# A gated delta-rule layer on 8 cores: relay of the inverse's base blocks by one DMA each way, spread by a masked multiplication

## The chip, the cores and the metric

One Trainium2 chip; the same program runs on all 8 cores at once. A core has TensorE (PE in the profile, its weight loads PEld), VectorE (DVE), ScalarE (ACT), GpSimd (POOL) and SyncE (SP), which in this kernel issues nearly all DMAs. The metric is the time on the device of the slowest core, in microseconds. There is no traffic between the cores: each takes one half of one of the four sequences.

## The reference, cut to what matters

One layer: adaptive norm, an input projection, a short convolution path, a gated delta rule with four heads, an output projection, and a gated feed-forward part. What the change touches is the delta rule, in particular the triangular system that each chunk solves:

```
k_beta = k * beta[..., None]
lower = where(strict, einsum('bhncd,bhnsd->bhncs', k_beta, k) * decay, 0.0)
tri = lower + eye(CHUNK)
rhs = concatenate([v * beta[..., None], k_beta * exp(g)[..., None]], -1)
sol = triangular_solve(tri, rhs, left_side=True, lower=True, unit_diagonal=True)
...
def step(state, inp):
    v_new = u_c - einsum('bhck,bhkv->bhcv', w_c, state)
    o_c = einsum('bhck,bhkv->bhcv', q_c, state) + einsum('bhcs,bhsv->bhcv', attn_c, v_new)
    state = state * exp(gl_c)[..., None, None] + einsum('bhck,bhcv->bhkv', k_c, v_new)
```

The kernel uses chunks of 128 tokens, which gives the same result.

## The kernel before, in words

A core goes through 16 blocks of 512 tokens: 8 that come before its own half (`nblk_pre`; only the state of the delta rule is needed of them) and 8 of its own (`full(b)`), for which the whole layer is computed. Each block has four chunks c of 128 tokens with four heads, so 16 matrices of 128x128 to invert. `M[:, c, :]` holds the four lower triangles of a chunk side by side (128x512 bf16), `T` will hold the inverses and `Q` their transposes.

The inverse is made in two parts. The 16x16 blocks on the diagonals, 8 for each matrix and 128 for a block of tokens, are inverted one to a partition by small VectorE instructions (`lane`, in five steps, tiles `lane_m`, `lane_z`, `lane_t`). Three levels of merging then double the size to 128: at each, TensorE multiplies M by T (`merge_y`, L708), VectorE masks the product (L1449), TensorE multiplies twice more (`merge_t`, L719 and L726), and ScalarE and VectorE bring the results back to T and Q.

Between the layout of M and one block to a partition there is a relay through DRAM, all of it issued by SyncE:
- `decay` (L948): as soon as VectorE has written `M[:, c, :]`, it is stored in `m_dr`, 128 rows of 1 KB, four times a block.
- `lane_in` (L957): eight DMAs gather the blocks on the diagonals, 16 partitions and 256 pieces of 32 B each, into `lane_m`.
- `lane_out` (L965): the 128 inverted blocks, `lane_t`, go to `lane_dr`.
- `lane_T` (L971): eight DMAs of 256 pieces of 32 B put them on the diagonals of T (shown in the profile as `arena<-lane_dr`, since T is a part of the tile `arena`). Everything else in T has to be zero: GpSimd clears T once at the start, and VectorE clears each chunk of it after its last `merge_y` (L1452, event `T0_dve`).

When they have landed (`T_in`), TensorE's first `merge_y` (level 4) may start, and VectorE's `base` step transposes T into Q (L1443).

The order of the steps is written out once (`order()`) and each engine's program goes through it; `weave` mixes lists of steps evenly. The inversion of a block runs beside the projections of the next one in the first half, and beside the feed-forward part of the block before in the second (`ffn_g`, `ffn_u`, the matmuls at L576). `base` comes first of the merge steps of a chunk, and the four chunks follow each other three steps apart. Events (`Ev`) are semaphores: `tick` counts up, `at` is what is waited for.

## Time and profile before

| | |
|---|---|
| median of 2 runs | 2718.64 us (2702.05 to 2735.24) |
| the profiled execution's own time | 2712.53 us |
| its span on the slowest core, 4 | 2711.4 us |
| spans of the 8 cores | 2669.2 to 2711.4 us |
| mean granted TensorE clock, core 4 | 0.934 |
| busy: TensorE, VectorE, ScalarE | 87%, 49%, 36% of the span |
| packets under 512 B | 80944 of 361171 |

The span runs from the first to the last instruction of a core; 1.1 us of the time lie outside. All rows are of core 4. The share of an engine is an average over stages with different limits. A row of the timeline gives start, duration, engine, line and tiles, and in brackets how long the engine stood idle before it and what ended that.

### The profile page before, as it was taken

The page shows a single profiled execution, that of the slowest core. Times are in us where ns is not written, and L with a number is a line of the kernel's source. Part 1 is how long each engine was busy: PE and PEld are TensorE (multiplying, and loading weights), DVE is VectorE, ACT ScalarE, POOL GpSimd, SP SyncE. Part 2 cuts the span into 40 slices and gives each one's busy share as a digit, 9 for nine tenths or more (in the row PEclk, how much of TensorE's full clock was granted, in tenths as well). Part 3 has the DMA queues.
Part 4 walks back from the last instruction along what each step waited for, and adds up shares of the span by engine and source line. Part 5 has one row for each costly group of instructions (what it writes and reads, how often), then busy time and mean ns, then how long its engine had stood idle before and what let it go on. Part 6 is the DMA issues. An engine that isn't in the chain of part 4 may idle for free.

```text
span 2711.4 us, 49166 instructions; the slowest of 8 cores (2669.2 to 2711.4 us)
## 1 busy us (share of the span) xinstructions
PE 2366.7 (87%) x15796; PEld 1288.8 (48%) x16040; DVE 1324.0 (49%) x2785; ACT 981.9 (36%) x1661; POOL 284.3 (10%) x573
## 2 busy tenths in 40 slices
PE   4779777767686899999999999999999999999888
PEld 1435444444553554454545445454544545454443
DVE  1125565666655634634553562564355256445512
ACT  1423543345543352253235225323522532441221
POOL 2200110101001110111011010101101010110100
PEclk9778889878797899999999999999999999999999
DMA  8844677565432325364452545445254544525544
GB/s 195 173 102 113 147 178 174 141 142 141 140 101 58 110 88 157 115 189 130 154 171 88 157 131 173 139 145 188 85 170 139 164 137 137 187 73 153 167 126 131
DMA packets 361171, 380.29 MB, mean 140 GB/s; under 512 B 80944, under 2 KB 314672, under 8 KB 360928
## 3 DMA queue, kind: packets, MB, share of 16 engines
q1 hardware_dynamic: 350688, 355.78, 43.1%
q0 software_dynamic: 10240, 21.35, 6.2%
q8 instruction: 142, 2.33, 0.4%
q14 instruction: 101, 0.83, 0.1%
HBM read 364.35 MB, written 52.95 MB: 154 GB/s over the span
## 4 chain that ended last, share of the span: by engine, by line
PE 68%; DVE 8%; DMA 8%; issue 7%; SPq 3%; ACT 3%; POOL 1%; DVEq 0%; ACTq 0%; POOLq 0%
PE ps L576 29%; PE ps L851 10%; PE ps L822 4%; PE ps L582 4%; PE ps L555 4%; PE ps L617 3%; SPq L971 2%; PE ps L708 1%; DMA arena<-b_bc 1%; PE ps L565 1%; DMA ring<-w_ada 1%; DMA arena<-w_down 1%; PE ps L628 1%; PE ps L726 1%; DMA arena<-lane_dr 1%
## 5 line engine op out<-in xcount | busy, mean ns | idle before, releaser
L576 PE MATMUL ps<-arena,ring 128*128 128x512 bf16 x2746 | 624.9, 380 | 5.2 <-DVE arena L1248 1.5
L576 PE MATMUL ps<-h1T,ring 128*128 128x512 bf16 (+1 forms) x1817 | 426.9, 384 | 21.1 <-DVE h1T L1248 10.8
L576 PEld LDWEIGHTS ps<-arena,ring 128*128 128x128 bf16 x2816 | 269.7, 98 | 301.7 <-issue 3.8
L851 PE MATMUL ps<-ring,arena 128*128 128x512 bf16 x1363 | 333.8, 390 | 2.2 <-issue 0.2
L576 PEld LDWEIGHTS ps<-h1T,ring 128*128 128x128 bf16 x1888 | 182.0, 102 | 213.7 <-issue 51.7
L1787 ACT ACTIVATE arena<-ps 128x512 f32<-128x512 f32 x176 | 104.3, 597 | 429.5 <-PE ps L576 429.5
L1565 DVE TENSOR_TENSOR arena<-ps,arena 128x512 bf16<-128x512 f32 x176 | 121.3, 689 | 226.8 <-PE ps L576 211.9
L851 PEld LDWEIGHTS ps<-ring,arena 128*128 128x128 bf16 x1408 | 135.0, 100 | 143.8 <-issue 15.8
L1449 DVE TENSOR_TENSOR arena<-ps,cmb 128x512 bf16<-128x512 f32 x192 | 131.5, 686 | 99.0 <-PE ps L708 97.7
L1026 POOL TENSOR_TENSOR st<-st,prm 128x1 f32<-128x1 f32 (+2 forms) x192 | 163.6, 852 | 28.7 <-POOL st L1080 0.8
L555 PE MATMUL ps<-ring,arena 128*128 128x512 f32 x224 | 109.8, 648 | 39.8 <-DMA ring<-w_ada 39.4
L708 PE MATMUL ps<-arena 128*128 128x128 bf16 x768 | 83.3, 237 | 63.8 <-DMA arena<-lane_dr 45.8
L1647 ACT ACTIVATE arena<-ps 128x512 bf16<-128x512 f32 (+1 forms) x82 | 48.1, 587 | 234.4 <-PE ps L576 234.4
L1260 DVE CAST arena<-ps 128x512 bf16<-128x512 f32 (+1 forms) x82 | 55.4, 676 | 151.9 <-PE ps L576 151.6
L582 PE MATMUL ps<-ring,h1T 128*128 128x512 bf16 x487 | 117.4, 383 | 1.9 <-issue 0.5
L822 PE MATMUL ps<-ring,arena 128*128 128x512 bf16 x496 | 112.5, 383 | 3.7 <-ACT arena L1777 2.4
L708 PEld LDWEIGHTS ps<-arena 128*128 128x128 bf16 x768 | 63.2, 106 | 110.5 <-issue 86.5
L1080 POOL TENSOR_SCALAR st<-st 128x1 f32<-128x1 f32 x96 | 21.2, 221 | 865.7 <-ACT xsb L1617 865.0
L1738 ACT ACTIVATE arena<-arena 128x512 bf16<-128x512 f32 x64 | 40.3, 629 | 178.4 <-DVE arena L1497 178.4
L617 PE MATMUL ps<-arena,diagq 128*128 128x512 bf16 x367 | 99.3, 395 | 6.0 <-ACT arena L1652 2.8
L1617 ACT ACTIVATE xsb<-xin 128x1024 bf16<-128x1024 f32 x64 | 67.1, 1049 | 84.9 <-DMA xin<-x_pre 75.4
L726 PE MATMUL ps<-arena 128*128 128x128 bf16 x768 | 80.3, 232 | 16.1 <-DVE arena L1484 9.6
(203 smaller groups left out, 3428.8 us busy)
## 6 DMA issues: line engine op xcount, KB each, us to landing
ring<-wgu_bf SPq DMA_DIRECT2D x80, 1024.0 KB, 7.3
ring<-win_bf SPq DMA_DIRECT2D x59, 1024.0 KB, 6.6
ring<-wdn_bf SPq DMA_DIRECT2D x32, 1024.0 KB, 6.4
xin<-x_own SPq DMA_DIRECT2D x48, 512.0 KB, 5.7
ring<-w_ada SPq DMA_DIRECT2D x10, 2048.0 KB, 11.0
xin<-x_pre SPq DMA_DIRECT2D x32, 512.0 KB, 7.7
ring<-wout_bf SPq DMA_DIRECT2D x16, 1024.0 KB, 13.1
out<-arena SPq DMA_DIRECT2D x32, 512.0 KB, 3.2
```

The source lines that it names most:

```text
L555: mm = pe.matmul(t[:], lhsT=crep[:, kc, :], rhs=src[:, kc, :], start=(kc == 0), stop=(kc == 7))
L576: mm = pe.matmul(t[:, 0:n], lhsT=wt[:, kc, j * P:(j + 1) * P], rhs=hT[:, kc, c0:TB], start=(kc == 0), stop=(kc == 7))
L582: mm = pe.matmul(t[:], lhsT=h1T[:, kc, c * P:(c + 1) * P], rhs=wt[:, kc, :], start=(kc == 0), stop=(kc == 7))
L617: mm = pe.matmul(bank[:], lhsT=diagq[:, cc, tap, :], rhs=qkvp[:, cc, 5 + tap:5 + tap + TB], start=(tap == 0), stop=(tap == 3))
L708: mm = pe.matmul(hs(t, h), lhsT=c4(M[set_of(b)], c)[:, h, :], rhs=c4(T, c)[:, h, :], start=not add, stop=not add or h == 3)
L726: mm = pe.matmul(hs(t, h), lhsT=c4(W, c)[:, h, :], rhs=c4(Q, c)[:, h, :], start=True, stop=True)
L822: mm = pe.matmul(t[:], lhsT=mixT[:, kc, tt * P:(tt + 1) * P], rhs=rtile(("o", b, hf))[:, kc, :], start=(kc == 0), stop=(kc == 7))
L851: mm = pe.matmul(psk(("fd", b, hf, tt))[:], lhsT=actT[:, J, tt * P:(tt + 1) * P], rhs=rtile(("d", b, hf, G))[:, j, :], start=(J == 0), sto ...
L1026: pool.tensor_tensor(out=ap, in0=ap, in1=bass.AP(half.tensor, half.offset, [list(half.ap[0]), [0, n]]), op=ALU.pow).then_inc(*done)
L1449: dve.tensor_tensor(out=c4(W, c), in0=ps3(("y", b, c, lvl)), in1=bch(cmb[:, lvl - 4, :]), op=ALU.mult).then_inc(*W_dve.tick(b, c, lvl))
L1565: dve.tensor_tensor(out=actT[:, J, :], in0=psk(("fu", b, J))[:], in1=sl[:, J % 2, :], op=ALU.mult).then_inc(*fa_dve.tick(b, J))
L1787: act.activation(out=sl[:, J % 2, :], in_=psk(("fg", b, J))[:], func=AF.Silu).then_inc(*fs_act.tick(b, J))
```

## The change: what it does

- `m_dr` becomes 16 matrices of 128x128 in a row, with a pitch of 16512 elements (`LP_`). The stores of `decay` write rows of 256 B, 512 for each store. With this pitch the 128 blocks on the diagonals have one constant step of 2064 elements between them, so **one** DMA with 128x16 pieces gathers them. A partition now holds another block than before; the lane steps are the same.
- The way back is **one** DMA into a new tile `base16`, 128 partitions x 16 matrices x 16 columns: partition p has row p of the block on the diagonal of each of the 16 matrices, packed.
- VectorE's `base` step now writes `T[:, c, :]` whole: the 16 columns of each matrix are repeated eight times and multiplied by a new mask (slice 5 of `cmask`, one where row and column lie in the same block of 16). The event `T16_dve` tells of it. The transposition waits for it, and so does TensorE's `merge_y` of level 4, which waited for `T_in` before.
- The clearing of T goes, on GpSimd at the start and on VectorE after each last `merge_y`; `lane_T` waits for `T16_dve` of the block before where it waited for `T0_dve`.

```diff
-    M_dr = [nc.dram_tensor("m_dr%d" % i, [P, 2048], BF, kind="Internal").ap() for i in range(2)]
+    LP_ = P * P + P
+    M_dr = [nc.dram_tensor("m_dr%d" % i, [16, LP_], BF, kind="Internal").ap() for i in range(2)]
...
+        base16 = carve(128, BF, 16)
...
-                pe.wait_ge(*(T_ev(b, c, lvl - 1) if lvl > 4 else T_in.at(b)))
+                pe.wait_ge(*(T_ev(b, c, lvl - 1) if lvl > 4 else T16_dve.at(b, c)))
...
-                sp.dma_start(out=M_dr[b % 2][:, c * 512:(c + 1) * 512], in_=M[set_of(b)][:, c, :]).then_inc(*m_out.dma(b, c))
+                dst = M_dr[b % 2]
+                sp.dma_start(out=bass.AP(dst.tensor, dst.offset + 4 * c * LP_, [[P, P], [LP_, 4], [1, P]]),
+                             in_=c4(M[set_of(b)], c)).then_inc(*m_out.dma(b, c))
...
-                for k in range(8):
-                    sp.dma_start(out=lane_M[16 * k:16 * k + 16, :].rearrange("p (a b) -> p a b", a=16),
-                                 in_=bass.AP(src.tensor, src.offset + k * (16 * 2048 + 16), [[P, 16], [2048, 16], [1, 16]])
-                                 ).then_inc(*m_in.dma(b))
+                sp.dma_start(out=lane_M[:].rearrange("p (a b) -> p a b", a=16),
+                             in_=bass.AP(src.tensor, src.offset, [[16 * P + 16, P], [P, 16], [1, 16]])).then_inc(*m_in.dma(b))
...
-                sp.wait_ge(*(T0_dve.at(b - 1, 3) if b else setup_pool.at("T")))
-                for k in range(8):
-                    sp.dma_start(out=T[16 * k:16 * k + 16, :, :].rearrange("p a (b c) -> p (a b) c", b=4)[:, :, 16 * k:16 * k + 16],
-                                 in_=bass.AP(lane_dr.tensor, lane_dr.offset + k * 16 * 256, [[16, 16], [256, 16], [1, 16]])
-                                 ).then_inc(*T_in.dma(b))
+                if b:
+                    sp.wait_ge(*T16_dve.at(b - 1, 3))
+                sp.dma_start(out=base16[:], in_=bass.AP(lane_dr.tensor, lane_dr.offset, [[16, P], [2048, 16], [1, 16]])
+                             ).then_inc(*T_in.dma(b))
...
-                pool.memset(T[:], 0.0).then_inc(*setup_pool.tick("T"))
...
             def base(b, c):
                 dve.wait_ge(*T_in.at(b))
+                if b == 0 and c == 0:
+                    dve.wait_ge(*cmb_in.at())
+                blocks = base16[:, 4 * c:4 * c + 4, :]
+                mask = cmb[:, 5, :]
+                dve.tensor_tensor(out=T[:, c, :].rearrange("p (a b c) -> p a b c", a=4, b=8),
+                                  in0=bass.AP(blocks.tensor, blocks.offset, [list(blocks.ap[0]), [16, 4], [0, 8], [1, 16]]),
+                                  in1=bass.AP(mask.tensor, mask.offset, [list(mask.ap[0]), [0, 4], [16, 8], [1, 16]]),
+                                  op=ALU.mult).then_inc(*T16_dve.tick(b, c))
                 if b:
                     dve.wait_ge(*v_mm.at(b - 1, c))
+                dve.wait_ge(*T16_dve.at(b, c))
                 dve.transpose(out=Q[:, c, :], in_=T[:, c, :]).then_inc(*Q0_dve.tick(b, c))
...
-                if lvl == 6:
-                    dve.memset(T[:, c, :], 0.0).then_inc(*T0_dve.tick(b, c))
...
+    ms.append((r // 16 == c // 16).astype(np.float32))
```

SyncE's queue at the relay of the first block, before (`w_ada` are weights of the modulation, `x_pre` the input):

```order
L948 DMA m_dr<-arena 128x512 [waits s_brow_in,s_M_dve]
L948 DMA m_dr<-arena 128x512 [waits s_M_dve] x3
L957 DMA lane_m<-m_dr 16x16x16 [waits s_m_out]
L957 DMA lane_m<-m_dr 16x16x16 x7
L942 DMA xin<-x_pre 128x1024 [waits s_xs_act]
L965 DMA lane_dr<-lane_t 128x256 [waits s_lane_dve]
L903 DMA ring<-w_ada 128x8x512 [waits s_bc_mm]
L971 DMA arena<-lane_dr 16x16x16 [waits s_lane_out,s_setup_pool]
L971 DMA arena<-lane_dr 16x16x16 x7
```

and after:

```order
L951 DMA m_dr<-arena 128x4x128 [waits s_brow_in,s_M_dve]
L951 DMA m_dr<-arena 128x4x128 [waits s_M_dve] x3
L960 DMA lane_m<-m_dr 128x16x16 [waits s_m_out]
L944 DMA xin<-x_pre 128x1024 [waits s_xs_act]
L967 DMA lane_dr<-lane_t 128x256 [waits s_lane_dve]
L905 DMA ring<-w_ada 128x8x512 [waits s_bc_mm]
L973 DMA arena<-lane_dr 128x16x16 [waits s_lane_out]
```

Eight entries have become one at two places; what stands between them is where it was.

VectorE's queue at the first merges of the first block, before:

```order
L1293 TENSOR_TENSOR sc<-sc,prm 128x16 [waits s_sc_dve,s_gc_mm]
L1443 STREAM_TRANSPOSE arena<-arena 128x512 [waits s_T_in]
L1449 TENSOR_TENSOR arena<-ps,cmb 128x512 [waits s_cmb_in,s_y_mm]
L1466 CAST arena<-ps 128x512 [waits s_t_mm]
L1449 TENSOR_TENSOR arena<-ps,cmb 128x512 [waits s_y_mm]
L1443 STREAM_TRANSPOSE arena<-arena 128x512 [waits s_T_in]
```

and after:

```order
L1293 TENSOR_TENSOR sc<-sc,prm 128x16 [waits s_sc_dve,s_gc_mm]
L1445 TENSOR_TENSOR arena<-arena,cmb 128x512 [waits s_T_in,s_cmb_in]
L1452 STREAM_TRANSPOSE arena<-arena 128x512 [waits s_T16_dve]
L1456 TENSOR_TENSOR arena<-ps,cmb 128x512 [waits s_y_mm]
L1471 CAST arena<-ps 128x512 [waits s_t_mm]
L1456 TENSOR_TENSOR arena<-ps,cmb 128x512 [waits s_y_mm]
L1445 TENSOR_TENSOR arena<-arena,cmb 128x512 [waits s_T_in]
L1452 STREAM_TRANSPOSE arena<-arena 128x512 [waits s_T16_dve]
```

A multiplication stands ahead of each transposition; the memset that followed each third L1449 of a chunk is gone.

TensorE's queue at the same place, before:

```order
L705 MATMUL ps<-identb 128x512 [waits s_ef_act]
L708 MATMUL ps<-arena 128x128 [waits s_T_in]
L708 MATMUL ps<-arena 128x128 x3
L617 MATMUL ps<-arena,diagq 128x512 [waits s_M_dve,s_setup_pool,s_setup_dve,s_halo_pool,s_pj_act,s_pj_dve]
L617 MATMUL ps<-arena,diagq 128x512 x3
```

and after:

```order
L707 MATMUL ps<-identb 128x512 [waits s_ef_act]
L710 MATMUL ps<-arena 128x128 [waits s_T16_dve]
L710 MATMUL ps<-arena 128x128 x3
L619 MATMUL ps<-arena,diagq 128x512 [waits s_M_dve,s_setup_pool,s_setup_dve,s_halo_pool,s_pj_act,s_pj_dve]
L619 MATMUL ps<-arena,diagq 128x512 x3
```

The order is the same; the first merge product waits for VectorE's event where it waited for the DMA's.

## Rows read from the trace of the kernel before

**Rows 1.** The page: busy time of each engine, share of the span, instructions.
```profile
PE 2366.7 (87%) x15796; PEld 1288.8 (48%) x16040; DVE 1324.0 (49%) x2785; ACT 981.9 (36%) x1661; POOL 284.3 (10%) x573
```

**Rows 2.** Waits: engine, line and releaser; us in total, times, longest.
```profile
DVE arena L1443 <- DMA arena<-lane_dr: 61.5, 12, 9.9
...
PE ps L708 <- DMA arena<-lane_dr: 45.8, 9, 12.8
```

**Rows 3.** Timeline, first block: the relay's issues, VectorE's first lane step, TensorE's first product.
```profile
162.25 0.18 DVE L1387 CAST lane_z<-lane_m 128x8 f32<-128x8 bf16 x1 [2.83 <-DMA lane_m<-m_dr]
...
172.65 8.77 SPq L971 DMA_DIRECT2D arena<-lane_dr  x8
...
183.75 0.59 PE L708 MATMUL ps<-arena 128*128 128x128 bf16 x4 [11.53 <-DMA arena<-lane_dr]
```

**Rows 4.** Timeline of SyncE's queue at 843 us: the gathers, with empty DMA queues.
```profile
843.00 3.75 SPq L957 DMA_DIRECT2D lane_m<-m_dr  x8
```

**Rows 5.** Landing of the gathers (L957), and the stores: KB, us to landing.
```profile
DMA to landing us min/median/max: 1.6/2.1/4.2
...
m_dr<-arena SPq DMA_DIRECT2D x64, 128.0 KB, 1.9
```

**Rows 6.** Stretches: length, busy us by engine, granted clock, DMA share, GB/s.
```profile
844.00:845.00 1.00, 0.93 (x14) 0.65 (x12) 0.30 (x1) 0.73 (x2) 0.00 (x0) 1.00 0.31 17
...
885.00:895.00 10.00, 7.03 (x65) 5.50 (x63) 9.95 (x22) 5.61 (x10) 1.48 (x4) 0.67 0.35 121
...
1040.00:1041.00 1.00, 0.76 (x4) 0.14 (x2) 0.00 (x0) 0.09 (x1) 0.00 (x0) 1.00 0.75 130
1041.00:1042.00 1.00, 0.00 (x0) 0.00 (x0) 0.00 (x0) 1.00 (x2) 0.00 (x0) 1.00 0.35 38
...
1044.00:1045.00 1.00, 1.00 (x5) 0.43 (x4) 1.00 (x3) 0.00 (x0) 0.00 (x0) 0.50 0.94 298
```

**Rows 7.** Timeline, the first two blocks beside a feed-forward part: SyncE's queue and TensorE.
```profile
1028.60 0.99 SPq L884 DMA_DIRECT2D ring<-wgu_bf  x2
1029.74 12.08 SPq L971 DMA_DIRECT2D arena<-lane_dr  x8
...
1043.60 0.59 PE L708 MATMUL ps<-arena 128*128 128x128 bf16 x4 [2.85 <-DMA arena<-lane_dr]
1043.98 6.58 PE L576 MATMUL ps<-arena,ring 128*128 128x512 bf16 x24
...
1280.18 0.38 PE L708 MATMUL ps<-arena 128*128 128x128 bf16 x4 [1.57 <-DMA arena<-lane_dr]
1280.41 5.34 PE L576 MATMUL ps<-arena,ring 128*128 128x512 bf16 x24
```

**Rows 8.** Timeline, second block (274 us) and ninth block (875 us): TensorE and VectorE.
```profile
274.08 0.39 PE L708 MATMUL ps<-arena 128*128 128x128 bf16 x4
277.81 0.38 PE L719 MATMUL ps<-arena 128*128 128x128 bf16 x4 [3.33 <-DVE arena L1449]
...
276.26 0.71 DVE L1443 STREAM_TRANSPOSE arena<-arena 128x512 bf16<-128x512 bf16 x1
276.90 0.65 DVE L1449 TENSOR_TENSOR arena<-ps,cmb 128x512 bf16<-128x512 f32 x1
...
874.32 0.69 DVE L1548 TENSOR_TENSOR arena<-arena,st 128x512 bf16<-128x512 f32 x1 [1.94 <-POOL st L1026]
...
875.25 0.58 PE L708 MATMUL ps<-arena 128*128 128x128 bf16 x4 [12.79 <-DMA arena<-lane_dr]
```

**Rows 9.** Groups by line and shape, VectorE: busy us, mean ns, idle before.
```profile
L1452 DVE MEMSET arena<- 128x512 bf16 x64 | 31.0, 485 | 3.5
...
L1372 DVE TENSOR_TENSOR arena<-arena 128x512 bf16<-128x512 bf16 x32 | 21.8, 682 | 0.0
...
L1424 DVE TENSOR_TENSOR arena<-lane_z,arena 128x512 f32<-128x512 f32 x16 | 17.2, 1076 | 0.7
...
L1437 DVE CAST lane_t<-lane_z 128x256 bf16<-128x256 f32 x16 | 4.6, 290 | 1.3 <-DVE lane_z L1430 1.2
```

More of the change, by code:

```diff
@@ L100, in emit @@
     dtb_d = din("dtb_bc", [P, 4])
-    cmask_d = din("cmask", [P, 5, P])
+    cmask_d = din("cmask", [P, 6, P])
     sel_d = din("sel", [48, 16, P])
@@ L135, in emit @@
         onesb = sb("onesb", [P, 2], BF)
-        cmb = sb("cmb", [P, 5, P], BF)
+        cmb = sb("cmb", [P, 6, P], BF)
         sel = sb("sel_s", [48, 16, P], BF)
@@ L263, in emit @@
             ev(n) for n in ("Q0_dve", "y_mm", "t_mm", "q_mm", "W_dve", "T_dve", "T_act", "Q_dve", "Q_act", "Qf_dve"))
-        m_out, m_in, lane_dve, lane_out, T_in, T0_dve = (
-            ev(n) for n in ("m_out", "m_in", "lane_dve", "lane_out", "T_in", "T0_dve"))
+        m_out, m_in, lane_dve, lane_out, T_in, T16_dve = (
+            ev(n) for n in ("m_out", "m_in", "lane_dve", "lane_out", "T_in", "T16_dve"))
         p_mm, R_dve, v_mm, vs_dve, vn_act, ds_mm, S_dve, Sb_act = (
@@ L1440, in base @@
                 dve.wait_ge(*T_in.at(b))
+                if b == 0 and c == 0:
[6 more added lines that the diff above has]
+                                  op=ALU.mult).then_inc(*T16_dve.tick(b, c))
                 if b:
                     dve.wait_ge(*v_mm.at(b - 1, c))
+                dve.wait_ge(*T16_dve.at(b, c))
                 dve.transpose(out=Q[:, c, :], in_=T[:, c, :]).then_inc(*Q0_dve.tick(b, c))
             def merge_y(b, c, lvl):
-                if b == 0 and lvl == 4:
-                    dve.wait_ge(*cmb_in.at())
                 dve.wait_ge(*y_mm.at(b, c, lvl))
```

## The prediction

> **What bounds the kernel now.** I read the page first. TensorE is busy for 2366.7 of 2711.4 us, 87% [rows 1], so a step that is moved on another engine counts only where TensorE stands idle for it. Then I asked the view of waits who waits for the relay [rows 2]: TensorE nine times for the blocks coming back (45.8 us together, 12.8 at most), VectorE for the same transfer twelve times, 61.5 us. The difference in counts matters: three more landings come just as TensorE arrives, without any spare time. The other four of the sixteen blocks have the data early. For the gather on the way out there is one wait in the whole program, VectorE's 2.83 us in the first block [rows 3]; later blocks find it landed. So 45.8 + 2.8 us is all that a faster relay could ever bring, 1.8% of the time, before its price.
>
> **The transfers.** In a block with empty DMA queues the eight gathers are issued in 3.75 us [rows 4], 0.47 apart, and each lands after a median 2.1 us [rows 5]: the last one starts 3.3 us after the first, so the whole takes about 5.4 us. Meanwhile the DMA engines are only 0.31 busy [rows 6]: 16 engines x 0.31 us for the 256/0.47 = 545 pieces of 32 B of a microsecond, which makes 9.1 ns of one engine's time for a piece. The engines wait for the issuing. One DMA with all 2048 pieces has the 2.1 us of one small transfer plus 1792 more pieces x 9.1 ns / 16 = 1.0 us, together 3.1: it lands 2.3 us sooner. That is the upper end. The lower end is 0: if pieces can't be fed faster than the 545 per us that the trace shows in this state, 2048 of them still take 3.75 us. No row shows a single DMA with so many pieces, so both ends stay.
>
> Where weights are queued ahead, the eight bring-backs take 8.77 us to issue in the first block [rows 3] and 12.08 in the first block that runs beside the feed-forward part [rows 7]: the queue is full. But in its last microsecond before the landing the engines are again only 0.35 busy, 38 GB/s [rows 6]; the weights are gone by then and the last issues trickle in. One DMA has its pieces right behind the weights. I take 1.7 us sooner here, between 2.3 (quiet) and the 1.1 that remain if the pieces start only at 1040.7, where the share falls, take 2048 x 9.1 / 16 = 1.2 us and land, as I allow, 0.6 after the last of them, at 1042.5 instead of 1043.6. An estimate nearer to the quiet case, since the issuing is what both have in common.
>
> **The added multiplication.** It writes 128x512 bf16 from two SBUF operands. The nearest row is the one at L1372, the same size between SBUF tiles: 682 ns [rows 9]; ends are 0.29 (the cast of 256 columns, L1437) and 1.08 us (L1424, which also reads one operand repeatedly). I take 0.68. TensorE's first merge product of a group now follows it and no longer the DMA itself, and a hand-over from VectorE to TensorE takes 0.26 us (product 276.90 + 0.65, next matmul at 277.81 [rows 8]). Price on that path: 0.68 + 0.26 = 0.94, less a little because the DMA's own hand-over costs something too: 0.9 us. As a rule for the same instruction, the Trainium skill (VectorE: DVE Perf Modes, "The perf-mode tier table") lets tensor_tensor between bf16 SBUF tiles run at twice the rate, which with its fixed term of 151 cycles makes an estimate of 0.42 us; rows 9 have no tensor_tensor whose operands are all bf16. By that rule the price would be 0.64 instead of 0.9 and the sum below some 3 us lower.
>
> Removed in exchange are 64 memsets at 0.485 us [rows 9], 31 us of VectorE against 64 x 0.68 = 44 added. Elsewhere than at the two places below, VectorE's +13 us lie in its idle half and cost nothing. Also removed: a memset of GpSimd at the start, where TensorE waits for weights, and seven issues of 0.47 us in each direction. SyncE's next loads are issued up to 3.3 us sooner; TensorE hardly waits for weights there, so 0. The mask is one slice more of a load at the start: 0.
>
> **The sum**, by blocks of 512 tokens (only the first of the four groups of a block pays on TensorE; in the others VectorE comes to its base step ahead of TensorE, and neither engine's order is changed):
> - First block. VectorE's 2.8 us wait for the gather goes: +2.8. The stores ahead of it are now rows of 256 B, 512 instead of 128 for each: their landing of 1.9 us [rows 5] grows by something between 0 and, if it doubled, 1.9; I take 0.3, since only the transfer's part grows. Then the bring-back, 1.7 - 0.9 = 0.8. Together 3.3 of the 11.53 us that TensorE waits there [rows 3].
> - Seven blocks where TensorE waits only for the bring-back: 45.8 - 11.53 - 12.79 = 21.5 us in seven waits, 1.57 and 2.85 among them [rows 2, 3, 7, 8]. Each gives 0.8: 5.6.
> - The three landings without spare time: 1.7 sooner covers 0.9: 0.
> - Clock: after the wait of 2.85 us TensorE is granted 0.50 [rows 6], the lower of its two levels (1.2 GHz), and the next 24 matmuls take 6.58 us; after the one of 1.57 us they take 5.34 [rows 7]. With 2.05 us left of the former I expect the shorter time: 1.2.
> - Four early blocks, as at 274 us [rows 8]: TensorE makes its product at 274.08, but VectorE comes to the base step only at 276.26, held by other work. The product now has to wait, and so has everything behind it on TensorE; but the next product waited for VectorE anyway (3.33 us). What counts is VectorE's own chain, longer by 0.68 + 0.1 of hand-over: 4 x 0.8 = -3.2.
> - The block at 875 us. TensorE waits 12.79 us for the bring-back [rows 8], the longest of all, yet VectorE is busy there too: its instruction ahead of the base step starts at 874.32 and ends at 875.0. An earlier landing brings nothing; the multiplication costs 0.8. And after that VectorE is busy for 9.95 of 10 us [rows 6], so its four groups pay 0.68 + 0.1 - 0.485 = 0.3 each, 1.2. Together -2.0.
>
> 3.3 + 5.6 + 0 + 1.2 - 3.2 - 2.0 = 4.9 us gained. The profiled execution took 2712.5 us; that makes 2707.6. It lay 6 us below the median of the two runs, 2718.64, so against the median I forecast **2714 us**.
>
> **Rivals.** (A) *One large DMA is no faster than eight small ones, and the multiplication is paid in full.* For it: nothing in the trace has 2048 pieces in one DMA, and a full queue may have to empty before it accepts them. Against: weight loads of 1024 pieces are issued in half a microsecond each (two in 0.99 us [rows 7]), and the engines stand 0.31 busy. Then the seven and the three blocks lose 0.9 each (9.0), the first 0.9 + 0.3, the early four 3.2, the one at 875 us 2.0, and two waits of about 2 us rise to about 3, past the one after which the clock fell: 2 x 1.24 = 2.5. Together 17.9: 2736.5 us. With s the time by which the relay lands sooner, the whole is (2.8/2.3) s + 8 (s - 0.9) - 0.3 + 1.2 - 5.2: it turns to a loss below s = 1.25 us. The Trainium skill (DMA: Bandwidth & Descriptors, "Specifications") puts line rate at pieces of 512 B or more, and the stores' rows fall from 1 KB to 256 B; the trace before has no such store, and by the rule they'd sit nearer to the doubled landing. (B) *All goes as well as the rows allow.* Relay 2.3 us sooner everywhere and 0.29 us for the multiplication, so a price of 0.55: seven blocks at 1.6 (some waits end there), 11.2; the first 2.8 + 1.75 = 4.5; clock 1.2; early blocks 4 x -0.4; the one at 875 us 0. Together 15.3: 2703 us. (C) *Nothing to be seen:* the bring-back lands 1.2 us sooner, and gain and price meet: 2718 us.
>
> **How the numbers follow.** Forecast 0.5, (A) 0.2, (B) 0.2, (C) 0.1. The forecast's own range is 2705 to 2722. The whole range takes in (A) and most of (B), and the two runs before lie 33 us apart themselves (2702.05 and 2735.24), so a median can shift by several us with no cause: 2693 to 2738. Two per cent (54 us), about what a measurement of this kernel can tell from no change, is more than any case here reaches; only something outside of them would: faster 0.02, slower 0.04, within 0.94.
>
> **What would show it.** Each relay one issue, landing about 3.1 us after it where the queues are quiet; no wait of VectorE for the gather in the first block; TensorE's waits at the first merge product down from 45.8 to about 36 us by the relay, now put down to VectorE's multiplication; the multiplication at about 0.68 us; in the early blocks a wait at that product where there was none; at 875 us nothing gained. Wrong I'd be if the bring-back landed less than 1.2 us sooner (A), if the multiplication took over 1 us, or if SyncE stood longer at its one issue than at eight.

## The result, and the profile after

The changed kernel took 2699.93 us in the median of 23 runs, the kernel before 2712.25 us in 22 on the same chip. The ratio is **0.9936, 95% interval 0.9911 to 0.9961**: 17 us faster, 11 to 24. In some executions the cores of one die, or of both, run at a lower clock and take longer; the two medians hold them, the ratios leave them out (the mean core below: only the dies concerned), and so the ratio says 17 us where the medians differ by 12. The forecast was 4.9 us faster. The profiled execution took 2695.91 us, its slowest core 2694.9.

The page's line of busy time, and two rows of its waits (engine, line and releaser; us in total, times, longest):
```profile
PE 2383.0 (88%) x16040; PEld 1289.7 (48%) x16040; DVE 1320.7 (49%) x2785; ACT 982.0 (36%) x1661; POOL 284.1 (11%) x572
...
PE ps L710 <- DVE arena L1445: 44.2, 9, 13.6
...
DVE arena L1445 <- DMA arena<-lane_dr: 32.9, 10, 10.1
```
Both are of the slowest core, 0 here and 4 before. VectorE's wait for the bring-back is halved (61.5 us before [rows 2]). TensorE's wait at the first merge product looks unchanged (45.8 before), though it is now put down to the multiplication. It is not the same wait: four of its nine are new.

The groups of VectorE's new base step (line, engine, operation, tiles, count | busy us, mean ns | idle before and its releaser):
```profile
L1452 DVE STREAM_TRANSPOSE arena<-arena 128x512 bf16<-128x512 bf16 x64 | 45.5, 711 | 6.7
L1445 DVE TENSOR_TENSOR arena<-arena,cmb 128x512 bf16<-128x512 bf16 x64 | 26.7, 418 | 33.3 <-DMA arena<-lane_dr 32.9 <-issue 0.3
```
The multiplication takes 418 ns, not the forecast's 0.68 us, less even than the memset of 485 ns that went [rows 9]. VectorE is busy 3 us less than before, not 13 us more.

The timeline of the first block, core 0 (start, duration, engine, line; in brackets the idle time before and its releaser):
```profile
161.19 0.36 SPq L960 DMA_DIRECT2D lane_m<-m_dr  x1
164.87 0.17 DVE L1387 CAST lane_z<-lane_m 128x8 f32<-128x8 bf16 x1 [1.07 <-DMA lane_m<-m_dr]
...
175.02 0.37 SPq L973 DMA_DIRECT2D arena<-lane_dr  x1
183.06 0.43 DVE L1445 TENSOR_TENSOR arena<-arena,cmb 128x512 bf16<-128x512 bf16 x1 [6.60 <-DMA arena<-lane_dr]
...
183.63 0.58 PE L710 MATMUL ps<-arena 128*128 128x128 bf16 x4 [9.32 <-DVE arena L1445]
```
Each relay is one issue of 0.36 us where 3.75 and 8.77 stood [rows 3, 4]. TensorE waits 9.32 us here and waited 11.53; VectorE still waits 1.07 us for the gather. From the end of the multiplication (183.06 + 0.43) to TensorE's product it is 0.14 us; wherever TensorE waits at this product the two profiles of the changed kernel have 0.14 to 0.15, not the 0.26 that the forecast took.

The second block: VectorE comes late to the multiplication, and TensorE, which did not wait here before [rows 8], does.
```profile
267.48 0.19 DVE L1286 SCALAR_TENSOR_TENSOR sc<-sc 128x32 f32<-128x32 f32 x1 [1.66 <-ACT sc L1690]
...
267.95 0.42 DVE L1445 TENSOR_TENSOR arena<-arena,cmb 128x512 bf16<-128x512 bf16 x1
...
268.52 0.38 PE L710 MATMUL ps<-arena 128*128 128x128 bf16 x4 [2.56 <-DVE arena L1445]
...
270.01 0.59 PE L721 MATMUL ps<-arena 128*128 128x128 bf16 x4 [1.11 <-DVE arena L1456]
```
Blocks 2 to 4 of the count from 0 show the same. At the next product the wait is 1.11 us where it was 3.33 [rows 8], so most of the new one is given back, as forecast: the two waits together are 3.67 us, 0.34 more than before.

The ninth block: VectorE is held by a gate product that waits for GpSimd, and the bring-back had landed 1.9 us before that product started. TensorE waits 13.58 us; it waited 12.79 [rows 8].
```profile
863.33 0.69 DVE L1553 TENSOR_TENSOR arena<-arena,st 128x512 bf16<-128x512 f32 x1 [1.94 <-POOL st L1027]
863.94 0.42 DVE L1445 TENSOR_TENSOR arena<-arena,cmb 128x512 bf16<-128x512 bf16 x1
...
864.50 0.58 PE L710 MATMUL ps<-arena 128*128 128x128 bf16 x4 [13.58 <-DVE arena L1445]
```

The first block beside a feed-forward part:
```profile
1019.76 0.99 SPq L886 DMA_DIRECT2D ring<-wgu_bf  x2
1020.91 2.04 SPq L973 DMA_DIRECT2D arena<-lane_dr  x1
...
1030.16 0.43 DVE L1445 TENSOR_TENSOR arena<-arena,cmb 128x512 bf16<-128x512 bf16 x1 [2.36 <-DMA arena<-lane_dr]
...
1031.95 0.39 PE L710 MATMUL ps<-arena 128*128 128x128 bf16 x4
1032.18 5.34 PE L578 MATMUL ps<-arena,ring 128*128 128x512 bf16 x24
```
With weights queued ahead the one issue takes 2.04 us (12.08 before [rows 7]; by the mean of the cores and of blocks 9 to 15, 2.5 after and 8.7 before). The blocks are there before TensorE asks for them, and its wait of 2.85 us has gone; the next 24 matmuls take 5.34 us, where they took 6.58.

**Landing, by all cores.** Blocks are counted from 0. Time from the first issue of a relay to its last landing, read from each core's timeline, mean of eight cores: the gather 5.8 us before and 3.4 after; the bring-back 5.7 before and 3.6 after where the queue is quiet (blocks 1 to 4 and 8), 11.4 and 9.9 in blocks 9 to 15. The last store ahead of the gather lands after 2.15 and 2.29 us.

### The profile page after: what moved, and what is told of

Its sections match the earlier page's. It is cut to its first block, busy times and chain, and to the rows that moved or that the text cites. A ratio compares the mean times of both kernels' runs of the same rounds, so it can differ in the third digit from the quotient of the medians.

```text
span 2694.9 us, 49245 instructions; the slowest of 8 cores (2668.8 to 2694.9 us)
## 1 busy us (share of the span) xinstructions
PE 2383.0 (88%) x16040; PEld 1289.7 (48%) x16040; DVE 1320.7 (49%) x2785; ACT 982.0 (36%) x1661; POOL 284.1 (11%) x572
## 4 chain that ended last, share of the span: by engine, by line
PE 73%; DVE 8%; DMA 8%; issue 6%; ACT 3%; POOL 1%; SPq 1%; DVEq 0%; ACTq 0%; POOLq 0%
PE ps L578 33%; PE ps L853 10%; PE ps L584 4%; PE ps L824 4%; PE ps L557 4%; PE ps L619 3%; PE ps L567 2%; DMA arena<-w_ada 2%; PE ps L630 2%; PE ps L710 1%; DMA arena<-b_bc 1%; DMA arena<-lane_dr 1%; PE ps L728 1%; DMA xin<-x_pre 1%; DVE arena L1520 1%
## 5 line engine op out<-in xcount | busy, mean ns | idle before, releaser
L578 PE MATMUL ps<-h1T,ring 128*128 128x512 bf16 (+1 forms) x1888 | 433.4, 382 | 16.2 <-DVE h1T L1248 9.6
L853 PE MATMUL ps<-ring,arena 128*128 128x512 bf16 x1408 | 340.3, 391 | 0.0
L557 PE MATMUL ps<-ring,arena 128*128 128x512 f32 x224 | 103.9, 618 | 39.3 <-DMA ring<-w_ada 39.3
L824 PE MATMUL ps<-ring,arena 128*128 128x512 bf16 x512 | 113.5, 382 | 4.2 <-ACT arena L1782 2.2
L619 PE MATMUL ps<-arena,diagq 128*128 128x512 bf16 x384 | 105.6, 408 | 3.0 <-ACT arena L1657 1.4
L1622 ACT ACTIVATE xsb<-xin 128x1024 bf16<-128x1024 f32 x64 | 67.2, 1050 | 69.7 <-DMA xin<-x_pre 60.8
```

The source lines that it names most:

```text
L557: mm = pe.matmul(t[:], lhsT=crep[:, kc, :], rhs=src[:, kc, :], start=(kc == 0), stop=(kc == 7))
L578: mm = pe.matmul(t[:, 0:n], lhsT=wt[:, kc, j * P:(j + 1) * P], rhs=hT[:, kc, c0:TB], start=(kc == 0), stop=(kc == 7))
L619: mm = pe.matmul(bank[:], lhsT=diagq[:, cc, tap, :], rhs=qkvp[:, cc, 5 + tap:5 + tap + TB], start=(tap == 0), stop=(tap == 3))
L824: mm = pe.matmul(t[:], lhsT=mixT[:, kc, tt * P:(tt + 1) * P], rhs=rtile(("o", b, hf))[:, kc, :], start=(kc == 0), stop=(kc == 7))
L853: mm = pe.matmul(psk(("fd", b, hf, tt))[:], lhsT=actT[:, J, tt * P:(tt + 1) * P], rhs=rtile(("d", b, hf, G))[:, j, :], start=(J == 0), sto ...
```

## The experiments

Two measures are used beside the ratio. One is the **mean core**: the mean span of the eight cores, over all executions, against the kernel before in the same comparison, with one standard error. The other is the **slowest core's lead**: how far the slowest core of an execution lies above the mean of its eight. The time of a run is the sum of both and the 1.1 us outside of the span. The kernel before had a mean core of 2682.9, 2685.3 and 2683.8 us in three comparisons and a lead of 16.8, 17.2 and 17.2 (each +- 1). "Stretch 8 to 15" is the time from the first merge product of block 8 to that of block 15. Times by block are read from the first matmul of that product on each core, and averaged over the eight cores of one execution. The edits are given in short, partly in words.

| kernel | ratio to before, 95% | mean core, us | lead, us |
|---|---|---|---|
| before again | 1.0010 (0.9984 to 1.0035) | -0.1 +- 1.7 | 19.0 |
| gather in one | 0.9989 (0.9965 to 1.0013) | -4.5 +- 1.3 | 17.9 |
| bring-back in one | 0.9988 (0.9966 to 1.0011) | -1.4 +- 1.4 | 15.8 |
| eights and multiplication | 1.0048 (1.0021 to 1.0074) | +11.2 +- 1.6 | 19.6 |
| changed kernel again | 0.9950 (0.9933 to 0.9967) | -6.9 +- 1.2 | 12.9 |
| dummies | 1.0022 (1.0002 to 1.0042) | +8.0 +- 1.2 | 14.8 |
| base step ahead | 0.9946 (0.9920 to 0.9972) | -12.6 +- 1.4 | 14.7 |
| multiplication twice | 1.0007 (0.9984 to 1.0030) | +5.3 +- 1.4 | 14.8 |
| both moves | 0.9909 (0.9881 to 0.9938) | -18.9 +- 1.3 | 15.3 |
| before, bring-back ahead | 1.0059 (1.0035 to 1.0082) | +18.1 +- 1.5 | 15.5 |

**The kernel before, again.** The first look at the two traces had shown an early gain that the forecast did not have, and three theories stood for it: V (VectorE's chain is shorter), S (SyncE is freed of 14 issues a block), C (chance).

> The kernel before once more, unedited, for a second profile of it. It serves as the yardstick for the early blocks: between the two first profiles the start of the first merge product moved 4.1 us earlier in block 0 and 8.1 us earlier by block 3, where the forecast had a loss of 3.2 us after the first block. If that early gain is a matter of chance (theory C), this profile's starts in blocks 1 to 5 differ from those of the first profile by 3 us or more. If it belongs to the change, they agree within 1.5 us. The ratio is 1.000 by every theory.

The ratio is 1.001. But the starts of this profile lie 5.1 us (block 1) to 7.0 us (block 2) ahead of those of the first profile, with no edit. Theory C holds for the profiles: the stretch up to block 4 differs by 5 us between two executions of the same kernel, and one pair of traces can't show a gain of that size there. From block 4 to the end the two agree within 1.4 us (2173.0 and 2171.6).

**The gather alone.**
```
-  for k in range(8): gather 16 partitions
+  one gather of 128 partitions; stores in rows of 256 B
   (bring-back: eight DMAs onto the diagonals, memset kept)
```


> Only the gather is one DMA (with the new layout of the staging buffer and stores in rows of 256 B). The bring-back is eight DMAs onto the diagonals and VectorE keeps its memset, as before. Theory of the forecast (the landing alone counts): only the first block waits for the gather, so 2.8 - 0.3 = 2.5 us gained, ratio 0.999, and no change in the steps from block 1 to block 15. Rival S (SyncE: seven issues of 0.47 us less in each block let the loads behind them start sooner): the early blocks gain another 1 us each, 6 to 9 us in all, ratio 0.997. Rival V (VectorE's shorter chain, multiplication of 0.42 us for a memset of 0.49 us): as the forecast, as nothing on VectorE is changed.

3 us faster by the ratio, 4.5 +- 1.3 by the mean core, where the forecast's theory had 2.5 and rival S 6 to 9: the run can't choose between 2.5 and 6. From block 4 on little moves (2170.2 us), so most of what it brings lies early. TensorE's waits between the products of blocks 0 and 4 for the weights of the modulation (w_ada) come to 1.1 us in sum, against 2.0 and 1.4 in the two profiles of before: SyncE's freed time brings no more than a microsecond there.

**The bring-back alone.**
```
-  for k in range(8): bring 16 partitions onto the diagonals of T; memset of T
+  one DMA into base16; T = base16 * mask
   (gather: eight DMAs, stores in rows of 1 KB)
```


> Only the bring-back is one DMA, with the masked multiplication; the gather is eight DMAs and the stores are rows of 1 KB, as before (the store of the inverted blocks puts its rows of 512 B in the order that the bring-back needs). Theory of the forecast with the measured multiplication of 0.42 us: the first block gains 1.7 - 0.6 = 1.1 us, the seven that wait only for the bring-back 1.1 each, the clock 1.2, and nothing in the early four: about 10 us, ratio 0.9963. Rival S: seven issues less on SyncE only in the bring-back, so half of the unexplained early gain, 3 us more. Rival V: the whole of the early gain of 5 us is here, 14 us, ratio 0.995.

The mean core gains 1.4 +- 1.4 us, the run 3 by the ratio. All three theories had 10 us or more, and all three missed. The bring-back lands as early as in the changed kernel (3.6 us quiet, 9.9 queued), so the landing is worth what it costs in multiplications, to within the error. What the expectation had too large can be read from TensorE's waits at the products (the table in the next section): it had the seven waits 1.1 us shorter each, 7.7 together, and they are 4.2 shorter; the block at 875 us, which it left out, waits 2 us longer.

**The multiplication with no issue saved.**
```
-  one gather, one bring-back into base16
+  for k in range(8): gather 16 partitions
+  for k in range(8): bring 16 partitions into base16
```


> The changed kernel, but with gather and bring-back in eight DMAs each, so the layout, the 256 B stores and the multiplication without the issues saved: what the multiplication costs or brings by itself. Theory of the forecast with the measured 0.42 us: eight waits longer by 0.42 + 0.26 - 0.1 = 0.6 us, the first block 0.3 for the stores, the early four and the block at 875 us about 0: 5 us slower, ratio 1.002, and the early blocks 1 to 4 no faster than before. With the multiplication at the 0.68 us of the forecast it would be 12 us slower. Rival V: the early blocks 1 to 4 still gain 5 us against before, so the ratio is 1.000. Rival S: the early gain is gone, 5 us slower.

13 us slower, 11.2 +- 1.6 by the mean core. The expectation was 5; V at 0 and S at 5 fall with it. The number is the one that the expectation names for 0.68 us, but the instruction takes 0.42 here too, so the agreement is chance. Its waits at the product:
```profile
PE ps L710 <- DVE arena L1449: 64.2, 15, 16.6
```
Fifteen waits on its slowest core, nine on that of before [rows 2]: the four new ones of the early blocks, and more in blocks 9 to 15, where the landings without spare time now miss. The stretch 8 to 15 took 1575.7 us against 1573.0. So the multiplication with its hand-over costs 11 us, and the landing of both relays gives back 18 (from +11.2 to -6.9). The expectation of 5 had put the three landings without spare time, the early four and the block at 875 us at nothing. Of the 10 us by which the waits grew (same table), the early four have 1.5, that block 2.0 and blocks 9 to 15 3.4.

**The changed kernel, again,** on the same chip as the next three.

> The changed kernel once more, unedited. The first comparison gave a ratio of 0.9936 (17 us) and the forecast's own sum 5 us, while gather alone and bring-back alone gave 3 us each. If the forecast's terms with the measured multiplication hold (theory F: 5 us plus 8 waits x 0.3 us of price saved = 7.4 us), the ratio is 0.997 to 0.998. If the two halves work together (rival S: SyncE freed of 14 issues a block) it is again 0.994.

The ratio, 0.995, lies between the two expectations; its interval holds S's 0.994 and just not F's 0.997. The parts tell more: the mean core gains 6.9 +- 1.2 us, near the 7.4 of theory F, and the lead falls from 17.2 to 12.9, another 4.3 +- 1.3. The first comparison shows the same lead, 13.2. Gather alone (-4.5) and bring-back alone (-1.4) add up to -5.9 +- 1.9, so the halves need not work together.

**SyncE held as before.**
```
+  for k in range(7): one small copy in DRAM (256 pieces of 32 B), behind each relay DMA
```


> The changed kernel with seven more small DMAs of 256 pieces of 32 B behind each of the two single DMAs of the relay (a copy in DRAM that nobody reads or waits for), so the relay's data land as early as in the changed kernel, but SyncE is held as long as before. Theory F (the landing alone counts): as the changed kernel, within 2 us. Rival S (the issues saved on SyncE count by themselves): the gain beyond F is lost, 8 to 12 us slower than the changed kernel, and ScalarE's wait for the pre-activation loads is back from 61 to about 75 us.

15 us slower than the changed kernel in the mean core, as S expected or more. The sign that S named, ScalarE's wait for the activations, seems to be there too, 60.8 us on the slowest core of the changed kernel and here
```profile
ACT xsb L1633 <- DMA xin<-x_pre: 74.3, 12, 15.9
```
But this wait differs from core to core by more than that (43 to 74 us here, 44 to 69 in the changed kernel's two profiles). By the mean of the cores it is 54.6 us, against 54.1 and 58.9: it isn't back. The time goes elsewhere. Between the first products of blocks 0 and 4, TensorE's idle time put down to w_ada loads grows from 1.8 us to 10.3 us (mean of the cores), and from block 4 on the dummies cost nothing. That is 8.5 of the 15 us; the rest is not accounted for. So extra DMAs in front of large loads are dear in the early blocks; that their removal was a gain does not follow, since the kernel before waits only 1.4 to 2.0 us for those loads.

**Dummies of one piece.**
```
-  [[D, 16], [64, 16], [1, 8]]    256 pieces
+  [[D, 1], [1, 8]]               one piece
```


> As the kernel with dummies, but each of the fourteen extra DMAs of a block moves a single piece of 32 B instead of 256, so they hold SyncE and give the DMA engines next to nothing to do. The dummies of 256 pieces had cost 15 us in the mean span of the cores against the changed kernel, nearly all of it between the first merge products of blocks 1 and 4. Rival S (SyncE's time counts there): the same 15 us, 1.002 against before. Theory F (what costs is the DMA engines' extra work or the queue entries in front of the other loads): within 3 us of the changed kernel, 0.996.

Neither: ratio 1.058 (1.047 to 1.069, from two executions of six), some 160 us slower than before. The kernel also waits for its last dummy at the end, which costs nothing: from the first product of block 15 to the end it takes 262 us, and 261 before. SyncE's issues take as long as in the run before (0.72 against 0.76 us each behind the gather, 1.20 against 1.22 behind the bring-back), so SyncE's time can't be the cause of the difference; loads land later (`ring<-w_ada` after 15.2 us against 13.3) and TensorE waits for weights of every kind:
```profile
PE ps L581 <- DMA ring<-wgu_bf: 57.8, 16, 10.0
```
Why DMAs of a single piece, all from one address, should do this, and more on some cores than others (2727 to 2900 us in the profiled execution), stays open.

**The multiplication twice.**
```
+  Q = base16 * mask     (the tile that the transposition fills next)
   T = base16 * mask
```


> The changed kernel with each masked multiplication made twice (the first into the tile that the transposition behind it fills anyway), so the price of the multiplication is doubled and nothing else changes: 0.42 us more in each base step. Theory F (only the first group of a block pays, on TensorE or on VectorE's chain): the first block and the seven that wait for the bring-back 8 x 0.42, the early four 4 x 0.42, the block at 860 us 4 x 0.42, together 6.7 us slower than the changed kernel. If the price lay in something else than VectorE's time on the path (the layout, the hand-over), under 3 us; if the other three groups of each block pay too, over 15 us.

```profile
263.51 0.42 DVE L1447 TENSOR_TENSOR arena<-arena,cmb 128x512 bf16<-128x512 bf16 x1
263.85 0.42 DVE L1451 TENSOR_TENSOR arena<-arena,cmb 128x512 bf16<-128x512 bf16 x1
264.37 0.71 DVE L1456 STREAM_TRANSPOSE arena<-arena 128x512 bf16<-128x512 bf16 x1
264.41 0.58 PE L710 MATMUL ps<-arena 128*128 128x128 bf16 x4 [3.33 <-DVE arena L1451]
```
12.2 +- 1.8 us slower than the changed kernel by the mean core, between the 6.7 of theory F and the 15 of the rival in which all groups pay. (The edit also puts the wait for TensorE's `v_mm` ahead of the multiplications; no idle time of VectorE is put down to it.) The waits that can be read grew by 5.5 us (same table), which is near theory F, and TensorE's idle time in its profile is no longer than in the changed kernel's (303.3 us and 303.1, mean of the cores). Its granted clock is lower: 0.9404 in the mean over the executions against 0.9424 (each +- 0.0005), and 0.2% of 2690 us are about 5 us, an estimate. Why it is lower is open. In the stretch 8 to 15 the cost of a wait can be read: over the cores of eight profiles it is longer by 1.4 us for each us of waiting at its merge products (correlation 0.83); after a wait of 2.85 us the granted clock was 0.50 [rows 6].

**The base step ahead.** An edit of VectorE's order alone:
```
+  for b in (1, 2, 3, 4, 8): move ("base", b, 0) ahead of ("scal0", b + 1),
+                            in block 8 ahead of ("gate_y", 8, 3)
```


> The changed kernel with VectorE's base step of the first group moved ahead in its order: in blocks 1 to 4 ahead of the decay scalars of the next block, for which VectorE waits 1.66 us with the bring-back long landed, and in the block at 860 us ahead of the last gate product, for which it waits 1.94 us. TensorE's wait of 2.5 us at the first merge product of blocks 1 to 4 should go, and 1.9 us of the 13.6 us at 860 us. Theory F: that wait is VectorE's order and the multiplication merely exposed it; some of it is given back at the next merge product, so 4 x 1 + 1.9 = 6 us less than the changed kernel, ratio to before 0.995. Rival: the next product waits for VectorE anyway and all of it is given back in blocks 1 to 4, so 2 us less.

```profile
269.36 0.42 DVE L1450 TENSOR_TENSOR arena<-arena,cmb 128x512 bf16<-128x512 bf16 x1
...
269.95 0.63 PE L715 MATMUL ps<-arena 128*128 128x128 bf16 x4
271.11 0.19 DVE L1291 SCALAR_TENSOR_TENSOR sc<-sc 128x32 f32<-128x32 f32 x1 [0.51 <-ACT sc L1695]
...
272.87 0.58 PE L726 MATMUL ps<-arena 128*128 128x128 bf16 x4 [2.29 <-DVE arena L1461]
```
The mean core gains 5.7 +- 1.8 us on the changed kernel, the expected 6. TensorE's wait at the early products is gone (2.55 us to 0.3), and the next product's grows from 1.11 to 2.29: 3.67 us of waiting became 2.29 on this core; by the mean of the cores the two waits of the four blocks fell from 14.9 us in sum to 11.1. In block 8 the wait falls from 13.3 to 11.1 us. The ratio to before does not show it (0.9946 and 0.9950), as the lead is 14.7 here and 12.9 there, each with an error of 1 to 2 us.

**Both moves.** The last edit, and on SyncE the bring-back directly behind the store of the inverted blocks, ahead of the weights and activations that stood between:
```
+  for b in range(16): move ("lane_T", b) directly behind ("lane_out", b)
```


> The changed kernel with two edits of the order: VectorE's base step moved as in the kernel with the base step ahead, and on SyncE the bring-back issued directly behind the store of the inverted blocks, in all sixteen blocks, so that the weight and activation loads that stood between the two are queued behind it. The bring-back should land about 4 us after its issue in every block, where it took 9.9 in blocks 9 to 15 and 10.2 in block 6. TensorE's wait at the first merge product of block 6 should fall from 7 to about 2 us, that of block 0 by about 2. Theory F: 8 us less than the kernel with the base step ahead, ratio to before 0.992. Rival: SyncE now stands still for 2 us behind each store and the loads come late, TensorE waits for weights in their place, and the ratio is 0.995 or worse.

```profile
662.59 0.32 SPq L974 DMA_DIRECT2D lane_dr<-lane_t  x1
664.25 0.37 SPq L980 DMA_DIRECT2D arena<-lane_dr  x1
664.77 2.44 SPq L893 DMA_DIRECT2D ring<-win_bf  x2
...
674.26 0.63 PE L717 MATMUL ps<-arena 128*128 128x128 bf16 x4
```
The bring-back lands after 3.4 us in the mean, 2.8 to 4.0 by block. TensorE's wait at the product of block 6 falls from 6.9 us to 0, that of block 0 from 8.8 to 6.3, and in blocks 9 to 15 none is left; 2.3 us of waiting for weights come in block 6, 0.6 to 1.3 in five late blocks. Ratio **0.9909**: this kernel beats both, by 19 us in the mean core and 22 us in the slowest against before (each the mean of the executions). The stretch 8 to 15 has no part in the gain of the move on SyncE: it took 1570.7 us, against 1568.1 in the changed kernel.

**The same move in the kernel before,** in blocks 9 to 15 alone:

> The kernel before (eight gathers, eight bring-backs onto the diagonals, memset), but with the bring-back issued directly behind the store of the inverted blocks in blocks 9 to 15, ahead of two weight loads and an activation load. It tests what the change did for the slowest core. In the kernel before, the cores wait 1.5 to 12.6 us in sum at the first merge products of blocks 9 to 15, and each us of that makes the stretch about 1.45 us longer; the stretch differs by 6 to 7.5 us between cores (standard deviation), 2 to 3 us in the changed kernel. Theory (the slowest core gains more than the mean core because waits that only some cores have go): the bring-back lands 5 us sooner, the waits fall below 1.5 us, the standard deviation of this stretch to 3 us, the mean core gains 5 us and the slowest 9 us, ratio 0.9967. Rival (the spread comes from something else, such as the clock by itself): the waits fall and the mean gains 5 us, but the standard deviation stays at 6 us or more and the slowest core gains no more than the mean.

```profile
1018.18 3.91 SPq L973 DMA_DIRECT2D arena<-lane_dr  x8
1022.19 0.39 SPq L944 DMA_DIRECT2D xin<-x_own  x1
1022.74 1.04 SPq L886 DMA_DIRECT2D ring<-wgu_bf  x2
1023.88 4.05 SPq L944 DMA_DIRECT2D xin<-x_own  x1
...
1032.78 3.57 PE L578 MATMUL ps<-arena,ring 128*128 128x512 bf16 x8 [4.86 <-DMA ring<-wgu_bf]
```
16 us slower, where 9 faster was expected. The bring-back lands after 6.0 us instead of 11.4 and no merge product waits, but the weights behind it are issued 3.91 us later, where one DMA holds them up by 0.36, and TensorE waits 2.5 to 3.4 us for them in each of six blocks (mean of the cores). In these blocks the move pays with neither: it made the stretch 8 to 15 19 us longer with eight issues (1592.1 against 1573.0) and 2.6 us longer with one. For the spread it is half an answer: the stretch differs by 5.2 us between cores, where 3 was expected and before has 6.1 and 7.5, too near to tell from eight cores. All executions tell more. The standard deviation of the eight spans within one execution is 12.3 +- 0.4 us in the kernel before and 10.8 +- 0.3 here, with the waits at the products gone and nothing else made faster; new waits for weights have come in their place.

**Both moves, but late blocks as changed.**

> The kernel with both moves, but with the bring-back ahead of the weight loads only in blocks 0 to 8; in blocks 9 to 15 it stands where the change has it. In the kernel with both moves TensorE no longer waits at any merge product of blocks 9 to 15 but waits 0.4 to 1.4 us a block for weights of the feed-forward part; the stretch from block 8 to 15 took 1570.7 us in the mean of the cores against 1568.1 in the changed kernel, and differed between cores by 1.9 us. Theory: a single bring-back is early enough there without the move, so the mean core gains 2.5 us against both moves and the stretch spreads by 2 to 3 us, as in the changed kernel; the slowest core gains 1 to 2 us: ratio to before 0.990. Rival: the waits at the merge products that come back in some cores cost the slowest core more than the weights did, ratio 0.992 or more.

There is no ratio for this run: the granted clock of cores 4 to 7 was some 0.93 throughout, in the kernel before too. On cores 0 to 3 the mean is 2662.5 us against 2685.9 for before: -23.4 +- 1.4, against -18.9 +- 1.3 with both moves on another chip, of all cores. That agrees with the expected 2.5 us more; that the slowest core gains too is not shown.

## Why the prediction came out as it did

The 2700 us of the first comparison lie inside the whole range of 2693 to 2738, but below the forecast's own, 2705 to 2722, and nearer to rival (B)'s 2703 than to the forecast of 2714. Of these 14 us, 6 are the baseline: the forecast started from 2718.64, the median of two runs, and the kernel before has 2712.25 in 22. The gain, 17 us there and 13 in the second comparison, was about three times the 4.9 us of the sum.

Where the mean core's gains and losses lie can be read from TensorE's waits at the first merge product of each block, in us, mean of the eight cores (for blocks 1 to 4 with the wait at the product behind it, to which a part is given back; before and changed: mean of two profiles):

| kernel | block 0 | 1 to 4 | 5 to 7 | 8 | 9 to 15 | sum against before | mean core |
|---|---|---|---|---|---|---|---|
| before | 12.0 | 13.5 | 11.5 | 11.2 | 5.4 | | |
| changed | 9.2 | 14.9 | 9.8 | 13.3 | 1.5 | -4.9 | -6.9 +- 1.2 |
| gather in one | 10.8 | 13.4 | 12.0 | 11.0 | 5.1 | -1.3 | -4.5 +- 1.3 |
| bring-back in one | 12.0 | 15.0 | 9.7 | 13.4 | 3.0 | -0.5 | -1.4 +- 1.4 |
| eights and multiplication | 14.1 | 15.0 | 12.4 | 13.2 | 8.8 | +9.9 | +11.2 +- 1.6 |
| base step ahead | 8.8 | 11.1 | 9.8 | 11.1 | 0.9 | -11.9 | -12.6 +- 1.4 |
| multiplication twice | 10.0 | 17.2 | 11.4 | 13.3 | 2.3 | +0.6 | +5.3 +- 1.4 |

In four of the six the waits account for the mean core within two errors. In the gather alone 3 us are left over, and in the multiplication twice nearly 5. Point by point:

- **The gather: right.** 2.4 us sooner (forecast 2.3). VectorE's wait of 2.83 us in the first block was to go; it differs from core to core (means of 4.1 and 3.9 us before, 3.4 and 0.8 after), and part of it is left. TensorE's wait in that block fell by 2 to 4 us (11.4 and 12.7 before, 9.7 and 8.6 after, mean of the cores), forecast 3.3.
- **The bring-back: right.** 2.1 us sooner with quiet queues and 1.5 with full ones; the forecast took 1.7 for full ones, between 2.3 for quiet ones and 1.1.
- **The stores: right.** 0.14 us more against 0.3. The doubled landing did not come; by the Trainium skill (DMA: Bandwidth & Descriptors, "Specifications") rows of 256 B are too small for line rate; here the landing grew by 0.14 us (2.15 to 2.29) and did not come near to double.
- **The duration of the multiplication: wrong.** 0.418 us, not 0.68. The row taken has the same size but not only bf16 operands, as the prediction itself said: in the kernel the second operand of L1372, `Erow`, is f32, which its row does not show. By the rule of the Trainium skill (VectorE: DVE Perf Modes, "The perf-mode tier table") the estimate was 0.42, and the trace agrees with it.
- **The price of the multiplication on the path: wrong, too high.** The forecast had 0.9 us. The hand-over to TensorE takes 0.146 us, not 0.26, and the DMA's own took 0.135 to TensorE and takes 0.10 to VectorE: 0.10 + 0.42 + 0.146 - 0.135 = 0.53 us, the 0.55 of rival (B). The 11.2 +- 1.6 us of the kernel with the multiplication and no issue saved look like the forecast's 12.4 (0.9 + 7 x 0.9 + 3.2 + 2.0), but that is chance: in that kernel the three landings without spare time pay too, and by its own prices the forecast would have had 15 there (12.4 + 3 x 0.9). In the other direction the landing's terms of the sum come to 17.3 us (2.8 - 0.3 + 8 x 1.7 + 1.2), and both relays in one gave 18.1 +- 2.0.
- **The seven blocks: right in the number.** 5.6 us; the waits fell by 1.7 in blocks 5 to 7 and by 3.9 in blocks 9 to 15. Partly by luck: 1.5 sooner less 0.53 is 1.0 for each and not 0.8, but several of these waits are shorter than 1.0 (block 7 has 1.0 in the mean before) and can't give that much.
- **The clock: right.** The 24 matmuls behind the first product of blocks 9 to 15 take 5.3 us on all cores of the changed kernel's two profiles. In the kernel before they take 6.6 to 7.0 us in eight of 112 cases, after waits of 2.3 to 4.8 us, though not after every such wait (once 5.3 after 3.0): 0.8 us a core in the mean, forecast 1.2 for core 4.
- **The early blocks: the size was wrong.** The new wait is there in all four, and most of it is given back at the next product, as forecast; moving the base step confirms it. The two waits together grew from 13.5 to 14.9 us, 1.4 where the forecast had 3.2. Two profiles of one kernel differ by 5 us in the length of this part, yet agree to 0.1 us in these waits. From block 4 to the end the two profiles of the changed kernel are 2.9 us shorter than those of before; of the mean core's 6.9 us, about 4 therefore lie ahead of block 4, where the sum had 0.1 (3.3 - 3.2) and the waits have 1.5 (2.9 - 1.4). With errors of about 2 us on that difference the rest is a hint, and its cause is open.
- **The block at 875 us (block 8): right.** The wait there grew by 2 us (11.2 to 13.3, mean of the cores), the interval up to it by 3.3, of which 2.1 came back in the next: 1.2 lost, forecast 2.0. Of the 2.1 some 0.8 are block 9's own shorter wait, so the block itself lost up to 2.0.
- **The late blocks: right in the mean.** With the waits in blocks 9 to 15 down from 5.4 us in sum to 1.5, the stretch 8 to 15 fell from 1573.0 to 1568.1.
- **What was missing: the slowest core.** The sum followed one core, and gave 4.9 us where the mean core gained 6.9 +- 1.2. The time is that of the slowest of eight. In the kernel before, each core waits a different amount at the products of blocks 9 to 15: 1.5 to 12.6 us in sum in the second profile, and a core's stretch 8 to 15 follows it (1564 to 1583 us, correlation 0.91). In the changed kernel the waits are 0 to 4.5 us and the stretch 1565 to 1572. The standard deviation of that stretch over the cores is 6.1 and 7.5 us before and 2.1 and 3.2 after. The lead of the slowest core fell by 4.3 us. The six kernels with the bring-back in one DMA have leads of 12.9 to 15.8 us, the three with eight in before's order 16.8 to 19.6 (each with an error of 1 to 2 us; dummies of one piece, which slow the cores by different amounts, have 33). The standard deviation of the eight spans within an execution says the same with less noise: 9.4 to 10.8 us in the six, 12.3 to 13.0 in the three (errors 0.3 to 0.9). The gather alone and the multiplication alone leave it as it was. That the waits are the way by which it does so rests on the correlation and on the kernel before with its bring-back ahead (10.8); it is the best supported reading, not a proof.
- **Rival (A)** failed by its first step: one large DMA is faster. **(B)** had the size of the whole nearly right, and its price of 0.55 us, but by a relay 2.3 us sooner everywhere, where full queues gave 1.5, and without the slowest core. **(C)** had the landing 1.2 us sooner; it was 1.5 to 2.1.

## What to carry to other kernels

When eight cores run the same program and the slowest sets the time, a wait that is small in the mean but differs between cores is worth more than its mean: read its sum on every core, not on one. When a relay is made of many small DMAs, put it in one before moving it ahead of weight loads, and move it only where something waits for it: in blocks 9 to 15 the move made the stretch 19 us longer with eight issues and 2.6 with one, and in block 6 with one it took a wait of 6.9 us away for 2.3 us of waiting for weights. Take the price of an added operation from rows with the same operand types, and look first whether the engine reaches it late because its order holds something else in front that waits.

## What the hardware showed that was not expected

One DMA of 2048 pieces of 32 B takes SyncE 0.36 us to issue and lands after 3.4 us; with weights in the queue it takes 2.5 us to issue where eight took 8.7 (mean of blocks 9 to 15 and of the cores). Fourteen DMAs of a single piece per block made the kernel some 160 us slower than before, fourteen of 256 pieces 6 us slower than before. The multiplication takes 418 ns with one operand repeated eight times over 16-element runs and the other repeated four times; no run has it without the repetitions. From the end of the multiplication to the start of the matmul it was 0.14 to 0.15 us every time TensorE waited at the product, whatever the block and the core, where rows 8 have 0.26 behind another of VectorE's instructions (L1449); and from the landing of the bring-back to that matmul in the kernel before 0.135.
